# Routing of an expert layer: key sums at 112 of 256 places, and the low parts of the weight tiles made by VectorE

## The diff under test

The sum of entry i of the first list and entry j of the second has (i+1)(j+1) sums at least as large, itself among them; so only the rows i < 4 with all 16 columns and the rows from 4 on with 4 columns are made, 64 + 48 = 112 sums a head instead of 256, by two additions a head instead of one. The place found in the 112 is turned back into i and j by six small operations instead of two, once for each of four blocks. The low parts of query tiles 2 to 15 and of up tiles 1 to 11 move from GpSimd into VectorE's program: those of the queries stand ahead of `top16` of their step, those of the up tiles behind it and ahead of the ranking of the step before.

```diff
@@ -1434,17 +1434,26 @@
     NG = SETS // G
     STEPS = NG * NB
     K = PEER_TOPK
+    WIDE, NARROW = 4, 4
+    assert all((i + 1) * (j + 1) > K for i in range(K) for j in range(K) if i >= WIDE and j >= NARROW)
+    SPLIT_AT = WIDE * K
+    CANDS = SPLIT_AT + (K - WIDE) * NARROW
     sub_keys = sb("sub_keys", [P, SETS, NKEYS], c=c)
     q_t = sb("q_t", [P, 2 * G, FRAMES], c=c)
     s = sb("key_scores", [P, 2, G, NKEYS], c=c)
     work = sb("key_work", [P, G, NKEYS], c=c)
     top_v = sb("top_v", [P, NB, SETS, K], c=c)
     top_i = sb("top_i", [P, NB, SETS, K], U32, c=c)
-    cand = sb("cand", [P, 2, 2, K * K], c=c)
-    cand_work = sb("cand_work", [P, 2, K * K], c=c)
+    cand = sb("cand", [P, 2, 2, CANDS], c=c)
+    cand_work = sb("cand_work", [P, 2, CANDS], c=c)
     best = sb("best", [P, NB, PEER_HEADS, K], c=c)
     place = sb("place", [P, NB, PEER_HEADS, K], U32, c=c)
-    place_half = sb("place_half", [P, 2, PEER_HEADS, K], U32, c=c)
+    place_half = sb("place_half", [P, 2, PEER_HEADS, K], c=c)
+    shifted = sb("place_shifted", [P, 2, PEER_HEADS, K], U32, c=c)
+    back = sb("place_back", [P, 2, PEER_HEADS, K], c=c)
     place_twice = sb("place_twice", [P, 2 * PEER_HEADS * K, 2], BF16, c=c)
     digits = sb("digits", [P, K], BF16, c=c)
     idx_b = sb("idx_b", [P, 2, PEER_HEADS, 2, K], BF16, c=c)
@@ -1641,8 +1650,16 @@
             def hits(b):
 
 
-                nc.vector.tensor_scalar(place_half[:, 0], place[:, b], 4, None, ALU.logical_shift_right)
-                settle(nc.vector.tensor_scalar(place_half[:, 1], place[:, b], K - 1, None, ALU.bitwise_and))
+                first, second = place_half[:, 0], place_half[:, 1]
+                nc.vector.tensor_scalar(shifted[:, 0], place[:, b], 4, None, ALU.logical_shift_right)
+                settle(nc.vector.tensor_scalar(shifted[:, 1], place[:, b], 2, None, ALU.logical_shift_right))
+                settle(nc.vector.scalar_tensor_tensor(out=first, in0=shifted[:, 1], scalar=float(WIDE - SPLIT_AT // NARROW),
+                                                      in1=shifted[:, 0], op0=ALU.add, op1=ALU.max))
+                settle(nc.vector.tensor_scalar(back[:, 0], first, -float(NARROW), float(NARROW * WIDE - SPLIT_AT),
+                                               ALU.mult, ALU.add))
+                settle(nc.vector.scalar_tensor_tensor(out=back[:, 1], in0=first, scalar=-float(K), in1=back[:, 0],
+                                                      op0=ALU.mult, op1=ALU.max))
+                settle(nc.vector.tensor_tensor(second, place[:, b], back[:, 1], ALU.add))
                 nc.vector.tensor_copy(place_twice[:], place_half[:].rearrange("p t h k -> p (t h k)").unsqueeze(2)
                                       .broadcast_to([P, 2 * PEER_HEADS * K, 2]))
 
@@ -1695,14 +1712,22 @@
             settle(nc.vector.tensor_reduce(frame[:, 0:1], diag[:], AX.X, ALU.add))
             for b in range(1, NB):
                 nc.vector.tensor_scalar(frame[:, b:b + 1], frame[:, 0:1], float(P * b), None, ALU.add)
+            for j in range(2, G + 1):
+                wq.split_lo(nc.vector, dve, j)
+            for t in ups[0][1:]:
+                low_u(t)
             for n in range(STEPS):
                 g, b = divmod(n, NB)
                 dve.wait_ge(s_copied, n + 1)
+                for j in queries[n]:
+                    if j + 1 < SETS:
+                        wq.split_lo(nc.vector, dve, j + 1)
                 top16(G, lambda x: s[:, n % 2, x], lambda x: work[:, x], lambda x: top_v[:, b, g * G + x],
                       lambda x: top_i[:, b, g * G + x], s_read)
+                for t in ups[n + 1] if n + 1 < STEPS else []:
+                    low_u(t)
                 if n:
                     rank_candidates(n - 1)
-            dve.wait_ge(ut.lo_done, sel_up)
             low_u(sel_up)
             rank_candidates(STEPS - 1)
             low_u(sel_up + 1)
@@ -1736,31 +1761,21 @@
 
         @block.gpsimd
         def _(pool):
-            def low_q(j):
-                wq.split_lo(nc.gpsimd, pool, j)
-
             nc.gpsimd.memset(zeros[:], 0.0).then_inc(zeros_done, 1)
-            for j in range(2, G + 1):
-                low_q(j)
-            for t in ups[0][1:]:
-                ut.split_lo(nc.gpsimd, pool, t)
             for n in range(STEPS):
                 g, b = divmod(n, NB)
-                for j in queries[n]:
-                    if j + 1 < SETS:
-                        low_q(j + 1)
                 pool.wait_ge(s_read, n + 1)
                 if n >= 2:
                     pool.wait_ge(cand_read, n - 1)
                 for x in range(2):
                     head = 2 * g + x
-                    last = nc.gpsimd.tensor_tensor(
-                        cand[:, n % 2, x].rearrange("p (i j) -> p i j", j=K),
-                        top_v[:, b, 2 * head].unsqueeze(2).broadcast_to([P, K, K]),
-                        top_v[:, b, 2 * head + 1].unsqueeze(1).broadcast_to([P, K, K]), ALU.add)
+                    for rows, width, at in ((slice(0, WIDE), K, 0), (slice(WIDE, K), NARROW, SPLIT_AT)):
+                        shape = [P, rows.stop - rows.start, width]
+                        last = nc.gpsimd.tensor_tensor(
+                            cand[:, n % 2, x, at:at + shape[1] * width].rearrange("p (i j) -> p i j", j=width),
+                            top_v[:, b, 2 * head, rows].unsqueeze(2).broadcast_to(shape),
+                            top_v[:, b, 2 * head + 1, 0:width].unsqueeze(1).broadcast_to(shape), ALU.add)
                 last.then_inc(cand_done, 1)
-                for t in ups[n + 1] if n + 1 < STEPS else []:
-                    ut.split_lo(nc.gpsimd, pool, t)
 
 
 class DownTiles:
```

## The program it belongs to

```python
q = jnp.einsum('nd,dhk->nhk', x, w_q)                 # 8 heads x 256
q1, q2 = jnp.split(q, 2, axis=-1)
s1 = jnp.einsum('nhk,hmk->nhm', q1, sub_keys[:, 0])   # 128 keys
s2 = jnp.einsum('nhk,hmk->nhm', q2, sub_keys[:, 1])
v1, i1 = lax.top_k(s1, 16)
v2, i2 = lax.top_k(s2, 16)
cand = (v1[..., :, None] + v2[..., None, :]).reshape(N, 8, 256)
cidx = (i1[..., :, None] * 128 + i2[..., None, :]).reshape(N, 8, 256)
sc, sel = lax.top_k(cand, 16)
eidx = jnp.take_along_axis(cidx, sel, axis=-1)
gate = jax.nn.softmax(sc, axis=-1)
...
a = jnp.einsum('nd,ned->ne', xk, u_emb[ek])           # up: 16384 experts x 1024
coef = jax.nn.gelu(a, approximate=False) * gk
return jnp.einsum('ne,ned->nd', coef, v_emb[ek])      # down
```

## Where the time went without the edit

| | before |
|---|---|
| time, median of 3 | 1776.13 us |
| the profiled execution: its time, its span | 1777.55 us, 1775.7 us |
| busy over the span: PE, DVE, ACT, POOL | 1704.8, 1129.7, 576.9, 928.7 us |
| granted TensorE clock over the span | 0.99 |
| from 460 to 620 us, most of the 16 steps, 160 us: PE, DVE, POOL busy | 152.5, 147.8, 68.5 us |
| from 620 to 660 us, the 12 up tiles behind the steps, 40 us: PE, DVE, POOL busy | 40.0, 31.7, 0 us |

### Profiler output for the unedited kernel

How to read it: one execution, slowest core, us unless ns; L and a number is a source line. 1 busy time by engine, 2 the same in 40 slices (tenths; PEclk the granted TensorE clock), 3 DMA queues, 4 the chain that set the end, 5 groups by cost and what they waited for, 6 DMA issues and landing times.

```text
span 1775.7 us, 23431 instructions
## 1 busy us (share of the span) xinstructions
PE 1704.8 (96%) x7830; PEld 1401.1 (79%) x7830; DVE 1129.7 (64%) x2970; ACT 576.9 (32%) x922; POOL 928.7 (52%) x801
## 2 busy tenths in 40 slices
PE   4999998997999999999999999999999999999997
PEld 4876867786778887888888888888888888888886
DVE  3238967634689976777722222223688888888886
ACT  4333213423322322222222222223333333333333
POOL 3653410000453304777777777771776777777720
PEclk9999999998999999999999999999999999999999
DMA  4321222104576844445556545553999999999991
GB/s 146 96 66 54 72 50 61 42 25 142 184 237 211 311 145 140 143 145 147 144 149 212 174 144 147 144 150 124 356 391 389 366 368 371 366 377 369 359 343 48
DMA packets 182642, 351.01 MB, mean 198 GB/s; under 512 B 35584, under 2 KB 118912, under 8 KB 182416
## 3 DMA queue, kind: packets, MB, share of 16 engines
q1 hardware_dynamic: 147744, 282.71, 48.1%
q0 software_dynamic: 34816, 67.41, 10.6%
HBM read 289.01 MB, written 61.02 MB: 197 GB/s over the span
## 4 chain that ended last, share of the span: by engine, by line
PE 60%; DVE 1%; ACT 0%; issue 0%; DVEq 0%; ACTq 0%
PE psum L369 20%; PE psum L371 20%; PE psum L370 20%; ACT sparse_rows L2002 0%; DVE mixed L1929 0%; DVE mixed L1917 0%; DVE v_lo L1868 0%; ACT v_hi L1985 0%; ACT rstd_final L2005 0%; DVE rstd_final L789 0%; DVE rstd_final L1920 0%; DVE rstd_final L791 0%; DVE rstd_final L793 0%; DVE rstd_final L797 0%; DVE rstd_final L1922 0%
## 5 line engine op out<-in xcount | busy, mean ns | idle before, releaser
L2080 POOL DMA_INDIRECT gate_map<-gate_total,gate_at x384 | 405.2, 1055 | 199.8 <-issue 113.1
L369 PE MATMUL psum<-x_hi,ts_hi_u 128*128 128x512 f32 x1024 | 399.7, 390 | 5.0 <-POOL ts_lo_u L1385 2.8
L371 PE MATMUL psum<-x_hi,ts_lo_u 128*128 128x512 f32 x1024 | 399.1, 390 | 0.0
L370 PE MATMUL psum<-x_lo,ts_hi_u 128*128 128x512 f32 x1024 | 399.0, 390 | 0.0
L1385 DVE TENSOR_TENSOR ts_lo_u<-ts_raw_u,ts_hi_u 128x1024 fp32r<-128x1024 f32 x117 | 143.4, 1226 | 339.0 <-ACT ts_hi_u L1380 336.1
L369 PE MATMUL psum<-v_hi,c_hi 128*128 128x512 f32 x768 | 298.8, 389 | 0.0
L370 PE MATMUL psum<-v_lo,c_hi 128*128 128x512 f32 x768 | 298.8, 389 | 0.0
L371 PE MATMUL psum<-v_hi,c_lo 128*128 128x512 f32 x768 | 298.8, 389 | 0.0
L1985 ACT ACTIVATE v_hi<-v_raw 128x1024 fp32r<-128x1024 f32 x128 | 135.8, 1061 | 312.6 <-PE psum L371 312.6
L1415 ACT ACTIVATE ut_out_u<-psum 128x512 f32<-128x512 f32 x128 | 76.5, 598 | 492.0 <-PE psum L371 492.0
L369 PEld LDWEIGHTS psum<-x_hi,ts_hi_u 128*128 128x128 f32 x1024 | 192.6, 188 | 46.0 <-POOL ts_lo_u L1385 3.2
(11 more groups left out here) (227 smaller groups left out, 2334.8 us busy)
## 6 DMA issues: line engine op xcount, KB each, us to landing
ts_raw_u<-in_peer_u SPq DMA_DIRECT2D x128, 512.0 KB
v_raw<-in_peer_v SPq DMA_DIRECT2D x128, 512.0 KB, 6.1
up_acts<-ut_out_u SPq DMA_DIRECT2D x128, 192.0 KB, 1.9
gate_map<-zeros SPq DMA_DIRECT2D x32, 768.0 KB, 5.8
act_in<-up_acts SPq DMA_DIRECT2D x128, 192.0 KB, 6.5
gate_in<-gate_map SPq DMA_DIRECT2D x128, 192.0 KB, 7.0
raw_in<-in_w_in SPq DMA_DIRECT2D x56, 256.0 KB, 2.8
ts_raw_wq<-in_peer_wq SPq DMA_DIRECT2D x16, 512.0 KB, 6.9
```

The source lines that it names most:

```text
L369: nc.tensor.matmul(out, l_hi, r_hi, start=first, stop=False)
L370: nc.tensor.matmul(out, l_hi, r_lo, start=False, stop=False)
L371: return nc.tensor.matmul(out, l_lo, r_hi, start=False, stop=last)
L2080: nc.gpsimd.indirect_dma_start(gate_cells, bass.IndirectOffsetOnAxis(places["gate_at"][:, b, j:j + 1], 0), dn.total[:, b, j:j + 1], None). ...
```

## Expected

TensorE bounds nearly everywhere, VectorE level with it in the 16 routing steps; +3 busy, +9 to +11 stalls, -9 old idle, 1 to 2 place arithmetic start TensorE's last 12 up tiles 4 to 7 us later: 1781.5 us, range 1773 to 1788.

## Measured

The kernel now needs 0.89% more time.

| | before | after |
|---|---|---|
| time, median | 1775.91 us (8 runs, 1773.56 to 1779.14) | 1792.43 us (8 runs, 1789.09 to 1794.59) |
| ratio, 95% interval | | 1.0089 [1.0076, 1.0101] |
| the profiled execution: its time, its span | 1777.55, 1775.7 us | 1789.89, 1788.1 us |
| routing block, from its first query matmul to the first up matmul of the next block | 427.42 to 677.23: 249.8 us | 424.39 to 688.13: 263.7 us |
| granted clock, mean over the span | 0.990 | 0.986 |

The change made the kernel 16.5 us slower. The two profiled executions are 12.3 us apart; the routing block is 13.9 us longer in them, and all the rest together some 1.5 us shorter, so the loss sits in this block. (The block begins up to 5 us earlier or later from one trace to another, of any of these kernels; so the block's own length is compared.)

The account below looks back on a forecast made before the run.

Parts of the forecast that it names:

- The busy sum grows by some 3 us: VectorE in the 16 routing steps: 22 low parts add 26 us, shorter searches of 112 sums save 23 us.
- VectorE stands still for about 9 us for the high parts of queries 7 and 8: Routing steps: low parts ahead of top-16 wait for high parts at 477.2 and 482.3 us, about 9 us formerly used for ranking.
- In later groups VectorE lags and stalls little: Routing steps after queries 7 and 8: VectorE runs late, so few new stalls; new stalls total +9 to +11 us.
- the sum: At the first of the last 12 up tiles: +3 busy, +9 to +11 stalls, -9 old idle, 1 to 2 place arithmetic.
- The way to the other side: Routing steps: high parts come early enough, VectorE never stalls, TensorE only loses 5.1 us of waits for GpSimd; 1771 us.

## Afterwards

### Why the prediction was right in direction and too small in size

The forecast was 1781.5 us, in a range of 1773 to 1788 us, and slower with a chance of 0.63. The kernel became slower, by 16.5 us and not by 5.4: 1792.4 us.

**The main cause.** VectorE works through its program in order, and the change put low parts ahead of work that was ready, though their high parts were not. It then stood still 20.4 us in the 16 steps, where it had stood still 8.8 us before. TensorE in turn waited 14.9 us for low parts instead of 5.1, and behind the three longest waits (3.5, 4.7, 5.2 us) ran at a granted clock of 0.50 (1.2 GHz for 2.4) for 4 to 5 us each. With the low parts moved and the 256 sums kept the kernel took 1803.1 us, with the 112 sums and nothing moved 1779.0 us. With the same instructions but the queries' low parts behind the top-16 the kernel took 1782.1 us instead of 1792.4; with those three waits filled by useless matmuls it took 1785.9 us.

VectorE's path from its first work in the steps to the start of the low part of up tile 12, by the traces (idle is the sum of the brackets on the way, the rest is the work chain):

| | length | idle | work chain |
|---|---|---|---|
| before | 151.6 | 8.8 | 142.8 |
| the change | 165.8 | 20.4 | 145.4 |
| queries' low parts behind the top-16 | 157.2 | 12.0 | 145.2 |
| waits filled | 161.2 | 15.8 | 145.4 |

**"The busy sum grows by some 3 us": right.** The work chain grew by 2.6 us: the shorter searches (418 to 268 ns) paid for nearly all of the 22 low parts of 1.2 us.

**"VectorE stands still for about 9 us for the high parts of queries 7 and 8": right.** It was 5.7 and 4.0 us. That the low part of up tile 1 would land 1.3 us later than before (489.5 for 488.2 us) was even too much, but TensorE's wait for it came out longer: VectorE finished it 61.2 us after TensorE's first query matmul of the block (485.6 - 424.4), 0.4 us later than GpSimd had (488.2 - 427.4), but TensorE, which had not waited 1.0 us for a query tile's low part this time and had come to full clock sooner in the block (0.9 us, see below), stood ready 2.1 us sooner, so its wait was 3.5 us instead of 1.0.

**"In later groups VectorE lags and stalls little": wrong, and this is the step that failed.** The stalls came back for query tiles 11, 12 and 15 and up tile 10: 1.7, 5.0, 2.4 and 0.5 us, 9.6 us in all. So the stalls of the steps were 20.4 us and not 9 to 11, VectorE came 14.1 us later to up tile 12 and not 3 to 5, and TensorE began that tile 11.6 us later and not 4 to 7.

The first reason could be read before: the order that stalls VectorE for query tiles 7 and 8 comes again in the next group. In the kernel before, ScalarE ended the high part of query tile 12 at 522.4 us, 14.2 us after VectorE had begun the top-16 of that step (508.3 us), as it ended that of tile 8 13.2 us after (482.2 and 469.0 us). In the change VectorE came to that step 9.3 us later and still stood still for 6.7 us.

The second is a loop that the sum left out: a late low part holds TensorE up, and with it the next high parts. That of query tile 12 began 96.9 us after the start of the block, against 94.0 us before, that of tile 15 135.6 us against 130.1. For the query tiles the way back goes by the loads and not by the buffer of the high part: ScalarE waited last for the raw tile, 2.8 us for tile 12 and 3.5 us for tile 15. SyncE issues these loads in order behind the stores of up tiles' results; the store of up tile 2 went out 81.4 us into the block for 79.0 before, the load of query tile 12 behind it at 87.2 us for 84.4. Where the half clock is taken out of the loop, by filling the waits, the stalls after the first group fell from 9.6 to 4.9 us and VectorE's idle time from 20.4 to 15.8 us; how the remaining 4.9 us divide between the two reasons is not shown. No run moved the loads, so what earlier loads would save is open.

**The clock was left out.** The sum priced only lateness, and the half clock that follows a wait at nothing. The three low-clock stretches cost 6.8 us by their rows; the kernel before had one such stretch in the steps, 530 to 535 us at 0.78, about 1.7 us with what lies just ahead of it. With the clock kept at 1.00 by filled waits the kernel took 6.5 us less. On TensorE's side the block adds up: 9.8 us more of waits, 6.8 - 1.7 us more at half clock, and 0.9 us less at the block's start, where the clock was at 0.50 for 5.8 us before and for 4.1 us after (windows of 1 us), make 14.0 us; measured 13.9. The Trainium skill, "TensorE: Matmul & The Clock Gate", section "HAM oscillation — how this bites in real kernels", describes this pattern, a wait in each loop that makes the next burst start at half clock, and charges half of the time spent there. The trace agrees: 14.35 us of matmuls in these stretches, 6.8 us lost.

**The way to the other side, 1771 us if VectorE never stalls.** It did stall; another order comes near that. With the queries' low parts behind the top-16 and those of the up tiles back on GpSimd the kernel took 1774.3 us, some 2 us less than before (ratio 0.9989, the interval ends at 0.9999).

**Load or order.** With the queries' low parts back on GpSimd VectorE made 11 fewer, and TensorE still waited 4.65 us for up tile 12, after one stall of VectorE of 10.4 us for the high part of up tile 7; the kernel took 1778.5 us. The same page of the Trainium skill ("TensorE: Matmul & The Clock Gate", section "Architectural detail: the array is 16× 32×32, not 1× 128×128") says that the queues of ScalarE and VectorE are strictly first in, first out; the 10.4 us of idle time with a ranking ready behind the wait agree. What stays open: how much of the 5.5 us that were left with the queries' low parts behind the top-16 (1782.1 against 1776.7 us of the kernel before) is a stall of this kind, 4.9 us there, and how much is the load of 11 low parts; the run that removed it removed both.

### What to carry to other kernels

Before work is moved to a faster engine, look at when its input is ready, not only at how long it takes: an engine that works in order pays the whole wait for an input with the work behind it, here 20 us of stalls in a change that added under 3 us to VectorE's work. The pattern of the first group is worth following through the later ones. Where an operation has to be moved, put it behind all work that is ready, and price a wait of TensorE not by its length alone: each of those of 3.5 to 5.2 us here cost 2.1 to 2.5 us more at half clock. And when two engines run level, price the feedback, since the one's delay postpones the inputs of the other, here also by a queue of loads that stood behind stores.

### What the runs showed of the hardware

GpSimd's additions took longer when VectorE's subtraction of two 128x1024 float32 tiles ran beside them. Four additions (64 and 48 sums, twice) in the kernel with the 112 sums alone, and then in the change, where VectorE had begun a low part of 1.20 us 0.15 us earlier:

```profile
480.47 0.99 POOL L1776 TENSOR_TENSOR cand<-top_v 128x64 f32<-128x64 f32 x4
```

```profile
484.55 1.89 POOL L1774 TENSOR_TENSOR cand<-top_v 128x64 f32<-128x64 f32 x4 [18.84 <-DVE top_i L1638]
```

The 0.90 us more are nearly what was left of VectorE's operation; with two low parts in a row the four took 3.02 us. VectorE's low part kept its 1.2 us. It cost nothing here, since the sums are ranked a step later.

The drop of the clock is not a matter of one wait's length alone: a wait of 2.24 us at the end of the block was followed by 1.00 in the kernel before and by 0.50 in the change.
